# A hybrid decoder step on eight cores: scan operands by chunk pair, rows loaded during the scan, products in another order

**Profiler page.** The page is one execution under the profiler, slowest core; times in us unless marked ns, Lnnn a source line. Parts: engine busy times, 40 slices in busy tenths (PEclk is TensorE's granted clock), DMA queues, the critical chain, the costliest instruction groups (busy, mean ns, idle before and its releaser), DMA issues.

```text
span 390.9 us, 7685 instructions; the slowest of 8 cores (383.6 to 390.9 us)
## 1 busy us (share of the span) xinstructions
PE 365.6 (94%) x3189; PEld 221.7 (57%) x3189; DVE 271.7 (70%) x605; ACT 107.2 (27%) x209; POOL 22.5 (6%) x33
## 2 busy tenths in 40 slices
PE   4899999999899998999999999999989999999875
PEld 2788988788453355666788776344563333343112
DVE  0528767485899989569942332598738997989972
ACT  2336425544418203421112300203232301011002
POOL 1020000000110046100000000100000000000000
PEclk9999999999999998999999999999999999999999
DMA  7998495112299761499897139999999999999961
GB/s 172 276 272 215 117 289 192 56 54 57 76 315 328 250 243 16 107 284 260 258 318 247 55 106 272 296 336 326 331 339 322 316 316 339 324 329 318 343 234 41
DMA packets 47347, 91.33 MB, mean 234 GB/s; under 512 B 3056, under 2 KB 27776, under 8 KB 46800
## 3 DMA queue, kind: packets, MB, share of 16 engines
q1 hardware_dynamic: 45600, 82.20, 66.8%
q0 software_dynamic: 1424, 8.06, 7.4%
q10 hardware_dynamic: 288, 0.58, 0.5%
HBM read 89.78 MB, written 1.05 MB: 232 GB/s over the span
## 4 chain that ended last, share of the span: by engine, by line
PE 58%; DVE 23%; DMA 12%; issue 4%; ACT 2%; SPq 1%; DVEq 0%
PE ps L696 11%; PE ps L671 11%; PE ps L909 6%; PE ps L741 5%; DMA v_late<-in_w_down 5%; DVE smp_sum L1748 4%; PE ps L913 3%; PE ps L681 3%; DVE conv_y L1598 3%; DMA rows<-in_rows 3%; DVE blk L1614 3%; DVE outer L1610 3%; PE ps L762 2%; DMA w_slot<-in_w_in 2%; DMA x_res<-in_x_own 2%
## 5 line engine op out<-in xcount | busy, mean ns | idle before, releaser
L671 PE MATMUL ps<-x_fm,w_slot 128*128 128x257 f32 x192 | 43.4, 382 | 0.0
L671 PEld LDWEIGHTS ps<-x_fm,w_slot 128*128 128x128 f32 x192 | 35.8, 189 | 6.3 <-issue 1.3
L741 PE MATMUL ps<-x_fm,w_slot 128*128 128x257 f32 x96 | 25.7, 430 | 6.9 <-DVE x_fm L1419 5.4
L741 PEld LDWEIGHTS ps<-x_fm,w_slot 128*128 128x128 f32 x96 | 20.3, 216 | 11.7 <-DVE x_fm L1419 5.4
L913 PE MATMUL ps<-w_slot,mem_fm 128*128 128x512 f32 (+1 forms) x64 | 25.7, 525 | 0.0
L909 PE MATMUL ps<-mem_fm,w_more 128*128 128x256 f32 x96 | 24.6, 394 | 0.0
L1598 DVE SCALAR_TENSOR_TENSOR conv_y<-glu_t,prm,conv_y 128x64 f32<-128x64 f32 x120 | 24.1, 274 | 0.0
L696 PE MATMUL ps<-w_slot,t_own 128*64 128x512 f32 (+1 forms) x88 | 20.3, 575 | 0.4 <-ACT t_own L1332 0.3
L909 PEld LDWEIGHTS ps<-mem_fm,w_more 128*128 128x128 f32 x96 | 17.1, 189 | 2.7
L1432 DVE TENSOR_TENSOR ext<-ps,x_root 128x514 f32<-128x514 f32 x9 | 6.2, 691 | 17.6 <-PE ps L671 9.5
L1312 ACT ACTIVATE u_tok<-ps 64x512 f32<-64x512 f32 x8 | 4.7, 591 | 48.8 <-PE ps L1024 48.8
(11 more groups left out here) (392 smaller groups left out, 698.6 us busy)
## 6 DMA issues: line engine op xcount, KB each, us to landing
w_slot<-in_w_in SPq DMA_DIRECT2D x27, 512.0 KB, 8.7
w_more<-in_w_gate_up SPq DMA_DIRECT2D x11, 512.0 KB, 15.1
w_early<-in_w_in SPq DMA_DIRECT2D x8, 512.0 KB, 9.3
w_slot<-in_w_gate_up SPq DMA_DIRECT2D x8, 512.0 KB, 17.5
w_slot<-in_w_down SPq DMA_DIRECT2D x7, 512.0 KB, 18.6
w_slot<-in_w_v SPq DMA_DIRECT2D x8, 384.0 KB, 4.6
w_more<-in_w_k SPq DMA_DIRECT2D x6, 512.0 KB, 12.0
w_more<-in_w_out SPq DMA_DIRECT2D x6, 512.0 KB, 6.2
```

The source lines that it names most:

```text
L671: ins = mm(ps[:, bank + a, 0:HALF], w[:, k, :], x_fm[:, k, HALF * a:HALF * a + HALF], start=(k == 0), stop=(k == KT - 1))
L741: ins = mm(ps[:, bank + a, 0:HALF], w[:, k, :], x_fm[:, k, HALF * a:HALF * a + HALF], start=(k == 0), stop=(k == KT - 1))
```

**Old kernel.**

| | before |
|---|---|
| time, median of 3 runs | 392.68 us |
| the profiled execution's own time | 392.7 us |
| its span, slowest core (core 2) | 390.9 us |
| TensorE (PE) busy | 365.6 us, 94% |
| VectorE (DVE) busy | 271.7 us, 70% |
| ScalarE (ACT) busy | 107.2 us, 27% |
| mean granted TensorE clock, core 2 | 0.995 |
| DMA | 91.33 MB, mean 234 GB/s |

**Task.**

```python
def step(S, inp):                       # S: 64x64 state of each of 8 heads
    r_t, w_t, k_t, v_t, a_t, b_t = inp
    sa = einsum("bhij,bhj->bhi", S, a_t)
    S = S * w_t + sa * b_t + v_t * k_t
    y = einsum("bhij,bhj->bhi", S, r_t)
    return S, y
...
xs = p + (p_prev - p) * tshift_mu       # p = h @ w_in, split into r, k, v, ...
kk = k * k_k;  kk = kk * rsqrt(max(sum(kk * kk), 1e-24))   # a_t = -kk, b_t = kk * a
...
mixed = (sigmoid(gA) * y_a + sigmoid(gB) * y_b) @ w_out
x = x + rms_norm(mixed, g_mix_post)
```

**Modification.**

1. `a_fm`, `b_fm`, `v_t`, `k_t`, `b_t` become views of one buffer `by_chunk`, ordered by pair of chunks first, then operand, then head pair. `rows` covers the first two of its four chunk pairs; it is now one load (six rows), issued after the fourth scan step's state product. `x_res` still waits for the last step's second output product (`y_done` 2), and no longer for `rows`.
2. The opening loads of the first three weight tiles go in a quarter and three quarters in place of two halves, in another order against the tiles of `x_fm`.
3. The sums of squared keys go between the fifth and the sixth of eight parts of the value projection; the turn of `b_fm` goes ahead of the last part of the next key projection; the values' shift and mix on VectorE goes behind `a_fm`, `b_fm`, `k_hat` for p of 1 or more.
4. The Gram matrices are issued between other slices of the convolution's products, and ScalarE preloads the sigmoid table at the end of each pair.

```diff
@@ buffers
-    a_fm = buf("a_fm", [P, NP, WIN])
-    b_fm = buf("b_fm", [P, NP, WIN])
-    v_t = buf("v_t", [P, NP, NC, HS])
-    k_t = buf("k_t", [P, NP, NC, HS])
-    b_t = buf("b_t", [P, NP, NC, HS])
+    by_chunk = buf("by_chunk", [P, NC // 2, 5, NP, P])
+    a_fm, b_fm, v_t, k_t, b_t = (by_chunk[:, :, j] for j in range(5))
...
+    def chunk_of(tiles, part, c, p):
+
+        return tiles[part, c // 2, p, HS * (c % 2):HS * (c % 2) + HS]
...
-        return 2 + 2 * (unit % 2)
+        return 4 - 2 * (unit % 2) if unit < NP else 2 + 2 * (unit % 2)
@@ opening loads
-                    first, last = slice(0, KT // 2), slice(KT // 2, KT)
+                    first, last = slice(0, KT // 4), slice(KT // 4, KT)
                     if i == 0:
                         sp.dma_start(x_fm[:, 0], A["x_win"][:, 0]).then_inc(x_landed[0], 16)
                     sp.dma_start(dst[:, first], src[:, first]).then_inc(first_landed[i], 16)
-                    if i:
-                        sp.dma_start(x_fm[:, i], A["x_win"][:, i]).then_inc(x_landed[i], 16)
-                    halves.append((dst[:, last], src[:, last], at))
+                    rest.append((dst[:, last], src[:, last], at))
                     if i == 2:
-                        for n in range(3, KT):
+                        for n in range(1, KT):
                             sp.dma_start(x_fm[:, n], A["x_win"][:, n]).then_inc(x_landed[n], 16)
-                            if n < 6:
-                                dst, src, at = halves[n - 3]
+                            if n <= len(rest):
+                                dst, src, at = rest[n - 1]
                                 sp.dma_start(dst, src).then_inc(w_landed[landed_by(at)], 16)
@@ GpSimd: bias of the gates, rows and own tokens
+            pool.wait_ge(bonus_taken, 1)
             for j in range(2):
                 pool.wait_ge(gates_kept, j + 1)
...
-            pool.wait_ge(past_taken, NC)
-            pool.dma_start(rows[:, 0:5, :], A["rows"][:, 2:7]).then_inc(rows_landed, 16)
-
-            pool.wait_ge(rows_landed, 16)
+            pool.wait_ge(past_taken, NC // 2)
+            pool.wait_ge(state_done, NC // 2)
+            pool.dma_start(rows[:, :, :], A["rows"][:, 2:8]).then_inc(rows_landed, 16)
+
             pool.wait_ge(y_done, 2)
             pool.dma_start(x_res[:, :], A["x_own"]).then_inc(own_landed, 16)
-            pool.dma_start(rows[:, 5:6, :], A["rows"][:, 7:8]).then_inc(rows_landed, 16)
@@ TensorE: projections by head pair
-            window_product(B_KEYS[p], 0)
+            window_product(B_KEYS[p], 0, 0, KT - 1)
             turns(p - 2, 2, 3)
+            window_product(B_KEYS[p], 0, KT - 1, KT)
...
-                window_product(B_VALS[p], 2, early, KT)
+                window_product(B_VALS[p], 2, early, SUMS_AT)
+                key_sums(p)
+                window_product(B_VALS[p], 2, SUMS_AT, KT)
                 if p == 1:
-                    pe.wait_ge(lora_taken, 4)
                     gate_products()
-                key_sums(p)
-                if p == 1:
                     pe.wait_ge(g_taken, 1)
                 turns(p - 1, 0, 2)
@@ TensorE: Gram matrices and convolution
-            pe.wait_ge(proj_taken, 2 * NP + 1)
+            pe.wait_ge(kk_kept, NP)
             chunk_grams(0)
-            pe.wait_ge(kk_kept, NP)
-            chunk_grams(1)
 
             pe.wait_ge(own_ready, 4)
             pe.wait_ge(proj_taken, 2 * NP)
-            row_part(0, B_CONV, h_halo, 0, KT // 2)
+            row_part(0, B_CONV, h_halo, 0, 2)
+            pe.wait_ge(proj_taken, 2 * NP + 1)
+            chunk_grams(1)
             turns(NP - 2, 2, 3)
+            row_part(0, B_CONV, h_halo, 2, 3)
             pe.wait_ge(fm_ready, NP)
             chunk_grams(2)
             chunk_grams(3)
-            row_part(0, B_CONV, h_halo, KT // 2, KT // 2 + 1)
+            row_part(0, B_CONV, h_halo, 3, KT // 2 + 1)
@@ ScalarE: by head pair
-                if p == 1:
-                    act.wait_ge(g_done, 1)
-                    go(g_fm[:, :, :].rearrange("p q n -> p (q n)"), ps[:, 7, 0:NP * OC], ACT.Copy).then_inc(g_taken, 1)
                 log_exp_table()
...
+                if p == 1:
+                    act.wait_ge(g_done, 1)
+                    go(g_fm[:, :, :].rearrange("p q n -> p (q n)"), ps[:, 7, 0:NP * OC], ACT.Copy).then_inc(g_taken, 1)
                 if p:
                     take_turns(p - 1)
+                nc.scalar.preload_act_table(ACT.Sigmoid)
@@ VectorE: by head pair
-                if p >= 2:
-
-                    dve.wait_ge(turn_done, 3 * (p - 2) + 1)
-                vals_mixed = shift_mix(B_VALS[p] + 1, 2, 2 * NP + p, v)
-                vals_mixed.then_inc(vals_ready, 1)
+                    mix_values(0)
...
-                stt(a_fm[:, p], kk_n[:, 0:WIN], -1.0, before[:, :], ALU.mult, ALU.mult)
-                tt(b_fm[:, p], tmp[:, 0:WIN], cum[:, :], ALU.mult)
+                stt(a_fm[:, :, p, :], chunks(kk_n[:, 0:WIN]), -1.0, chunks(before[:, :]), ALU.mult, ALU.mult)
+                tt(b_fm[:, :, p, :], chunks(tmp[:, 0:WIN]), chunks(cum[:, :]), ALU.mult)
                 tt(k_hat[:, p], k_new[:, 0:WIN], cum[:, :], ALU.mult)
 
+                if p:
+                    mix_values(p)
```

More of the change, by code:

```diff
@@ L54 @@
 WARM = 3
+SUMS_AT = 5
 SOLVE_FIRST = 20
@@ L326, in hybrid_step @@
     u_tok = buf("u_tok", [P, NP, 2, HS])
-    mv = b_fm[:, :, :].rearrange("p q (n s) -> p q n s", s=HS)
+    mv = b_fm
     mem_gram = k_hat[:, :, :].rearrange("p q (n s) -> p q n s", s=HS)
@@ L532, in _ @@
         def _(sp):
-            halves = []
+            rest = []
             for i, (name, kind, k, c0, *width) in enumerate(LOADS):
@@ L665, in window_product @@
             def window_product(b, bank, first=0, last=KT):
-                landed(b)
+                if first == 0:
+                    landed(b)
                 w = slot(b).rearrange("p (k c) -> p k c", c=P)
@@ L736, in first_products @@
                             pe.wait_ge(first_landed[b], 16)
-                        if k == KT // 2:
+                        if k == KT // 4:
                             landed(b)
@@ L769, in turns @@
                 for n in range(first, last):
-                    src = (vals[:, p % 2], k_hat[:, p], b_fm[:, p])[n]
+                    src = (vals[:, p % 2], k_hat[:, p])[n] if n < 2 else None
                     if 3 * p + n >= 2:
@@ L774, in turns @@
                     for i in range(NC // 2):
-                        ins = tr(ps[:, 6 + (3 * p + n) % 2, P * i:P * i + P], src[:, P * i:P * i + P], const("ident"))
+                        part = src[:, P * i:P * i + P] if n < 2 else b_fm[:, i, p, :]
+                        ins = tr(ps[:, 6 + (3 * p + n) % 2, P * i:P * i + P], part, const("ident"))
                     ins.then_inc(turn_done, 1)
@@ L837, in chunk_grams @@
             def chunk_grams(unit):
-                p, left = unit % NP, b_fm if unit < NP else k_hat
+                p = unit % NP
                 if unit >= 2:
@@ L844, in chunk_grams @@
                     cols = slice(HS * c, HS * c + HS)
-                    ins = mm(ps[o, gram_bank(unit) + h, HS * (c // 2):HS * (c // 2) + HS], left[head(h), p, cols], a_fm[head(h), p, cols])
+                    ins = mm(ps[o, gram_bank(unit) + h, HS * (c // 2):HS * (c // 2) + HS],
+                             chunk_of(b_fm, head(h), c, p) if unit < NP else k_hat[head(h), p, cols], chunk_of(a_fm, head(h), c, p))
                 ins.then_inc(gram_done, 1)
-            pe.wait_ge(proj_taken, 2 * NP + 1)
+            pe.wait_ge(kk_kept, NP)
             chunk_grams(0)
-            pe.wait_ge(kk_kept, NP)
-            chunk_grams(1)
             pe.wait_ge(own_ready, 4)
             pe.wait_ge(proj_taken, 2 * NP)
-            row_part(0, B_CONV, h_halo, 0, KT // 2)
+            row_part(0, B_CONV, h_halo, 0, 2)
+            pe.wait_ge(proj_taken, 2 * NP + 1)
+            chunk_grams(1)
             turns(NP - 2, 2, 3)
+            row_part(0, B_CONV, h_halo, 2, 3)
             pe.wait_ge(fm_ready, NP)
@@ L861, in _ @@
             chunk_grams(3)
-            row_part(0, B_CONV, h_halo, KT // 2, KT // 2 + 1)
+            row_part(0, B_CONV, h_halo, 3, KT // 2 + 1)
             own = NC - 1
-            pe.wait_ge(gram_taken, NP - 1)
-            for n, src in enumerate((b_fm, k_hat)):
+            pe.wait_ge(gram_taken, NP)
+            for n in range(2):
                 for p in range(NP):
@@ L869, in _ @@
                         ins = mm(ps[head(own % 2), 2 + h, HS * (NP * n + p):HS * (NP * n + p) + HS],
-                                 src[head(h), p, HS * own:HS * own + HS], r_hat[head(h), p, :])
+                                 k_hat[head(h), p, HS * own:HS * own + HS] if n else chunk_of(b_fm, head(h), own, p), r_hat[head(h), p, :])
             ins.then_inc(own_gram, 1)
@@ L925, in chunk_values @@
                 for c, o, n, h in heads():
```

(24 more changed lines are left out.)

**Effect.** The kernel now needs 1.1% less time.

The changed kernel takes 387.99 us (median of 6 runs, 386.37 to 390.58) against 392.35 us before: a ratio of 0.9888 with a 95% interval of 0.9855 to 0.992. It is faster, by 4.4 us, where 7 us were forecast; the time lies within the range given. Executions that a slower state of a whole die disturbed are left out of every comparison; on the chips of the experiments there were many, so that three of the experiments have only one or two runs to compare.

The account below looks back on a forecast made before the run. The prediction took TensorE (94% busy) to bound the kernel almost everywhere, so only its removed waits count: 2.5 + 1.4 + 3.0 + 1.1 = 8.0 us, less 0.8 us, giving 385.5 us, range 381.0 to 390.5 us.

Parts of the forecast that it names:

- The opening: Start of the kernel: half as many bytes ahead of the first products, x_fm tiles no sooner; a gain of 2.5 us.
- The step that failed: Around the solve: TensorE gets back only its waits, 1.4 us for kk_root and 1.6 us for s_new, 3.0 us together.
- waits that open elsewhere: Anywhere in the kernel: 0.8 us taken off the summed gain of 8.0 us.
- The projections: Projection products: both waits for the copy of b_t go, since its turn is issued earlier; 1.4 us together.
- Between the projections and the solve: Last projection to solve: VectorE's chain shortens by two to three microseconds, TensorE gets back its kk_root wait, 1.4 us.
- Behind the scan: After the scan: rows load leaves the chain, x_res lands near 249 us, VectorE then bounds; 1.1 us counted, not 18.
- The strongest way to the other side: Rows load inside the scan delays fill weights, smaller opening loads pace TensorE; together costing 11 us, ending at about 396 us.

**Why the prediction was right in direction and too large.**

The prediction was faster by 7 us, to 385.5 us; the kernel went from 392.35 to 387.99 us, by 4.4 us. Its range, 381.0 to 390.5 us, held the time, and it gave the largest chance to a change within 2%.

**The main cause of the outcome.** TensorE bounds the kernel, and the change took idle time of TensorE away ahead of the block solve and within it. The surest part is the new order of products: from the opening to the solve's first products it takes 109.5 us in place of 111.7 us in the mean over the cores, and within 0.4 us of that on every core of every trace with the new order. With only the order put back, that stretch had its old length, 111.4 us on the median core against 111.3 us before, so this part is shown by experiment. Then the wait of 1.6 us for small VectorE products is gone (1.4 us in the mean), which, with stops of TensorE of 0.5 us in the mean that the kernel before had there, makes the next stretch 2.0 us shorter. The opening's last product starts 1.6 us earlier in the first trace (32.0 to 30.4 us); in the six later traces with the same opening loads it started at 30.8 to 31.8 us, so that this part is between 0.2 and 1.6 us. In the first trace the gains are 6.2 us with the smaller ones; the next point is where 2.4 us of them went.

**The step that failed** is that what TensorE gets back in waits, 3.0 us around the solve, would last, with 0.8 us off for waits that open elsewhere. The wait for the small VectorE products (`s_new`, 1.6 us) did go, because GpSimd's gate additions no longer run beside them: the first of these VectorE products took 1.1 us before and 0.4 us after on the slowest cores, and 1.7 to 1.8 us in the kernel in which GpSimd was let ahead again. But the stretch behind it, of some 500 matmuls and weight loads, most of them small, grew by 2.4 us (13.6 to 16.0 us). So of the 3.0 us forecast around the solve, 3.5 us in the mean were had by then, and 1.1 us were left at the scan's start. In the mean over the cores TensorE was idle for 1.4 us in it, which the profile puts down nearly all to "issue" (0.1 us before); the rest was matmuls that followed each other more slowly, on one core at a mean granted clock of 0.90.

With GpSimd let ahead again, TensorE waited 1.7 us, and the stretch behind took 13.9 us, where a kernel that kept this order of GpSimd and differed only behind the scan's start took 18.3 us on the same chip; the whole kernel's time was the same (ratio 0.9882 against 0.9888). With the caches and key weights held back from that stretch, it took 13.7 us, and on five of eight cores there was no stop: 27.7 us from the solve's corner products to the scan, against 31.6 us in the changed kernel on the same chip. So the loss is contention: TensorE came faster to a place where its own instructions come late while loads run. That the loads cause these stalls is shown; that the delayed thing is the read of the instructions is inferred, from where they stall.

TensorE's trace has 6,378 matmuls and weight loads and 25 reads of 16,384 bytes on the instruction queue, one for every 255 or so. In the changed kernel the stops stand near number 2,708 of these instructions (2,699 to 2,717, every core) and at 2,963 (seven of eight cores); in the kernel before, where there were fewer, most stood at 1,439 and 2,453 (three cores each), four blocks of 254 apart. The Trainium skill, "Runtime: NRT & Kernel Launch", section "Instruction fetch mechanics", says that an engine's instructions are refilled in blocks of 16 KiB, or 256 instructions, through a DMA queue of its own. The trace agrees with that size. The section also calls the cost of crossing such a boundary "mostly hidden"; here most crossings showed none, but one cost up to 3.2 us with the DMA engines busy and 2.0 us with them idle (core 4 of the kernel before), so the measurement decides. Why a crossing stalls with idle DMA engines stays open.

**The opening**, put at 2.5 us: 1.6 us at most. The size was too large. The longest wait for an `x_fm` tile stayed (5.4 us before, 5.7 us after on the slowest cores), which fits what was said, that these tiles come no sooner. Alone on the kernel before, the new opening loads gave a ratio of 0.9997 (0.9928 to 1.0066), so it isn't shown that they are worth 1.6 us of time, or anything.

**The projections**, put at 1.4 us: 0.7 us. Both waits for the copy of `b_t` went, as forecast, but the copy of `g_fm`, which the change moved behind ScalarE's exponentials, now holds TensorE for 0.6 us. That wait was in the diff and could have been read there.

**Between the projections and the solve**, put at 1.4 us for the `kk_root` wait: 1.5 us in the mean (56.2 to 54.8 us, from the small decay products of the last head pair to the solve's first products). On the median core it is 1.1 us, since the wait for the masking of a Gram matrix grew by 0.3 us; the mean has 0.3 us more from stops on three cores of the kernel before. That the longer shortening of VectorE's chain would bring no more than TensorE's own waits was right.

**Behind the scan**, put at 1.1 us (without a working) and not the 18.8 us that the chain gave the two loads: 0.4 us in the mean. The bound by TensorE's product of `y_fm` was right and one step short: these products and their sample parts run to 250.6 us in the changed kernel, and the first turn comes right behind them, so loads that have landed by then gain nothing by landing sooner. With the rows loads put back behind the scan, half of the cores lost nothing and the others 0.5 to 1.7 us, 0.6 us in the mean.

**The strongest way to the other side**, that the rows load inside the scan delays the fill weights: it didn't happen. The load took 16.4 us to land, and the stretch from the scan's start to the first turn stayed at 80.04 us on seven of eight cores.

**What to carry to other kernels.**

Where one engine is busy 94% of the time, add up its own waits first, then ask for each what it was hiding: a wait in a stretch of many small instructions may only have been paying ahead for their delivery, and it must be tested with the loads moved away as well. A load at the head of the chain says who came last, not by how much; what ended just before it sets the gain. Where a bulk load isn't needed soon, start it behind a burst of small matmuls and not at its start: here it could begin 13 us later, and the scan that uses the first of it was no longer (80.1 us).

**What the runs showed of the hardware that was not expected.**

- TensorE stopped inside groups of 64x64 products without a semaphore between them, for up to 3.2 us, after the loads of the caches (2 MB) and of the first key weights had been issued; with those loads held back five of eight cores had no such stop at all. How the delay arises isn't shown: the stop near instruction 2,708 comes some 4 us after the last read of the instruction queue had ended (153.5 to 154.6 us, stop at 158.7 us on the slowest core of the change), and a stop of 2.0 us in the kernel before fell where the DMA engines were idle.
- Such a stop, or a wait of 1.6 us, was followed by a lower granted clock on some cores and not on others: 0.59 of full speed in the 3.5 us from 151.0 us on in the slowest core before, 0.72 from 170 us on in the kernel with the rows loads put back behind the scan.
- The same kernel differs by chip in this: from the second Gram unit of `k_hat` to the scan the changed kernel took 16.0 us on one chip and 17.5 us on another, and its ratio to before was 0.9888 and 0.9937. TensorE was idle there for 1.4 and 1.8 us in the mean, and one core in the first case and six in the second had a mean granted clock of only 0.90 to 0.91.
- While GpSimd added gate rows, a VectorE product of 128x256 elements from SBUF took 1.1 to 2.0 us on most cores in place of 0.42 us, and the one behind it, with an operand in PSUM, 0.44 us as ever (0.88 us for two). On all eight cores, before and with GpSimd let ahead, that first product ended 0.28 to 0.32 us after an addition of GpSimd had ended. The Trainium skill, "SBUF — State Buffer", section "SBUF: two separate sides", describes an exclusive lock on a shared port pair, which a VectorE operation with two SBUF inputs needs against a GpSimd operation that reads SBUF. The trace agrees, with these numbers.
